# Values of two dilated groups projected in token order, their rows reordered by SBUF-to-SBUF transfers

### What does this kernel compute?

```python
h = rmsnorm(x, norm1[l])
proj = h @ w_in[l]
qa, ka, va, qb, kb, vb, gate_pre = jnp.split(proj, splits, axis=-1)
o_a = dilated_mixture(qa, ka, va)            # 3 groups of 4 heads of 64: (window, dilation) (128, 1), (512, 4), (2048, 16)
o_b = stick_breaking_attention(qb, kb, vb)   # 4 heads of 64
```

### What does the change do?

All tiles of values are projected with the tokens in order. For groups 1 and 2 the result goes from PSUM to a new buffer `v_rows`, and four transfers per tile, put in the SyncE queue, bring every fourth row of it to its place in `v`. Mixer A waits for these transfers before the products of groups 1 and 2 with the values.

```diff
+def sync_spread_rows(k, sp, st):
+    m, g, i, dil = st.m, st.g, st.i, ORDER[st.g]
+    n = P // dil
+    for sem, value in reached(k, [st.copied, *st.after]):
+        sp.wait_ge(sem, value)
+    for r in range(dil):
+        sp.engine.dma_start(m.v[i * n:(i + 1) * n, r, g * 256:(g + 1) * 256], m.v_rows[g - 1][r::dil, i, :]).then_inc(
+            k.loads["v_in"].sem, 16)
...
 def tensor_dil_values(k, pe, st):
...
     pe.wait_ge(k.drained[turned.bank].sem, turned.empty)
+    if g:
+        for sem, value in reached(k, [m.v_spread]):
+            pe.wait_ge(sem, value)
...
+    m.v_rows = [place(k, f"{tag}vr{i}", AT_WORK + 79 + 4 * i, [ST, 256]) for i in range(2)]
...
+    def keep_v_by_turns(g):
+
+        def evacuate(i, use):
+            k.v_moved += ORDER[g]
+            m.v_spread = (k.loads["v_in"], 16 * k.v_moved)
+            return [copy_out(k, use, m.v_rows[g - 1][:, i, :], k.bank[use.bank][:, 0:256], after=start),
+                    SpreadRows(m, g, i, emptied(k, use), start)]
+        return evacuate
+
     def project_v(name, g):
-        dil = ORDER[g] if g < 3 else 1
-        tiles = [slice(i * P, (i + 1) * P) if dil == 1 else slice(i, S, dil) for i in range(ST)]
-        return project_tokens(k, name, hx, tiles, keep_v(g))
+        tiles = [slice(i * P, (i + 1) * P) for i in range(ST)]
+        return project_tokens(k, name, hx, tiles, keep_v_by_turns(g) if g in (1, 2) else keep_v(g))
```

More of the change, by code:

```diff
@@ L328 @@
 LOADS = ("ident_in", "masks_in", "vectors_in", "lambda_in", "rows_in", "ctx_rows_in", "dft_in", "rope_in",
-         "gla_in", "raw_in0", "raw_in1", "rows_out")
+         "gla_in", "v_in", "raw_in0", "raw_in1", "rows_out")
 def set_up(nc, ins, out, counted):
@@ L346, in set_up @@
     k.bank = [k.psum[:, 512 * i:512 * (i + 1)] for i in range(8)]
-    k.turn, k.slabs, k.marks = 0, [], {}
+    k.turn, k.slabs, k.marks, k.v_moved = 0, [], {}, 0
     k.homes_taken, k.lodger = 0, [None, None]
@@ L1275, in vector_split_out @@
         k.drained[st.use.bank].sem, k.drained[st.use.bank].mark(dve, st.use.empty))
+SpreadRows = namedtuple("SpreadRows", "m g i copied after")
 DilScores = namedtuple("DilScores", "m n g i par keys use")
@@ L3429 @@
 SYNC = {
-    Prepare: sync_prepare, LoadRows: sync_load_rows, LoadDft: sync_load_dft, LoadRope: sync_load_rope,
+    Prepare: sync_prepare, SpreadRows: sync_spread_rows, LoadRows: sync_load_rows, LoadDft: sync_load_dft, LoadRope: sync_load_rope,
     LoadMasks: sync_load_masks, Store: sync_store,
```

### What does the profiler show before the change?

One profiled execution on the slowest core, in us unless ns is written; L12 is line 12 of the kernel. 1 busy time (PEld: TensorE's weight loads), 2 busy tenths in 40 slices (PEclk: granted clock), 3 DMA queues, 4 the chain that ended last, 5 costly groups with the idle time before them and its releaser, 6 DMA issues. The chain is left out here.

```text
span 4370.5 us, 53200 instructions
## 1 busy us (share of the span) xinstructions
PE 3885.2 (89%) x21486; PEld 3238.2 (74%) x21486; DVE 1482.1 (34%) x2791; ACT 1432.6 (33%) x2434; POOL 1408.4 (32%) x1236
## 2 busy tenths in 40 slices
PE   6999899999889999887878778999987778878999
PEld 5776788888668888665767667888865567767887
DVE  3422422243325222433444534111142344444113
ACT  3434333233443233333332223211132433333222
POOL 2313444443144444110322222332322023233443
PEclk9999999999989999886788888999999778879999
DMA  3122222221322322100111330221211011111332
GB/s 105 59 87 97 87 96 88 89 95 58 106 73 92 107 97 97 53 22 6 49 53 54 101 112 29 68 64 52 66 41 65 15 34 30 34 39 48 104 100 68
DMA packets 309688, 299.42 MB, mean 69 GB/s; under 512 B 5771, under 2 KB 306885, under 8 KB 308933
## 3 DMA queue, kind: packets, MB, share of 16 engines
q1 hardware_dynamic: 307392, 295.06, 20.9%
q10 hardware_dynamic: 2052, 0.95, 0.1%
HBM read 293.90 MB, written 2.10 MB: 68 GB/s over the span
## 5 line engine op out<-in xcount | busy, mean ns | idle before, releaser
L544 POOL TENSOR_TENSOR w_lo<-w_raw,w_hi 128x512 fp32r<-128x512 f32 (+1 forms) x928 | 1091.5, 1207 | 2458.4 <-ACT w_hi L186 2458.4
L704 PE MATMUL banks<-b_h,w_hi 128*128 128x512 f32 (+1 forms) x1728 | 637.2, 369 | 31.3 <-DVE b_h L2069 18.6
L706 PE MATMUL banks<-b_h,w_lo 128*128 128x512 f32 (+1 forms) x1728 | 619.2, 358 | 0.0
L705 PE MATMUL banks<-b_h,w_hi 128*128 128x512 f32 (+1 forms) x1728 | 618.7, 358 | 0.0
L186 ACT ACTIVATE w_hi<-w_raw 128x1024 fp32r<-128x1024 f32 (+1 forms) x480 | 421.5, 926 | 373.7 <-PE banks L706 301.7
L704 PE MATMUL banks<-a_h,w_hi 128*128 128x512 f32 (+1 forms) x1344 | 518.7, 386 | 12.5 <-POOL w_lo L544 8.7
L706 PE MATMUL banks<-a_h,w_lo 128*128 128x512 f32 (+1 forms) x1344 | 510.6, 380 | 0.0
L705 PE MATMUL banks<-a_h,w_hi 128*128 128x512 f32 (+1 forms) x1344 | 507.2, 377 | 0.0
L704 PEld LDWEIGHTS banks<-b_h,w_hi 128*128 128x128 f32 x1728 | 341.6, 198 | 101.9 <-issue 30.5
L705 PEld LDWEIGHTS banks<-b_h,w_hi 128*128 128x128 f32 x1728 | 342.5, 198 | 49.7 <-issue 2.3
L706 PEld LDWEIGHTS banks<-b_h,w_lo 128*128 128x128 f32 x1728 | 341.7, 198 | 48.6
(11 more groups left out here) (330 smaller groups left out, 6996.6 us busy)
## 6 DMA issues: line engine op xcount, KB each, us to landing
w_raw<-w_in SPq DMA_DIRECT2D x48, 1024.0 KB, 5.1
w_raw<-w_mod SPq DMA_DIRECT2D x48, 1024.0 KB, 5.2
w_raw<-w_up SPq DMA_DIRECT2D x44, 1024.0 KB, 5.1
w_raw<-w_ffn_in SPq DMA_DIRECT2D x40, 1024.0 KB, 5.1
w_raw<-w_in SPq DMA_DIRECT2D x40, 512.0 KB, 3.8
w_raw<-w_down SPq DMA_DIRECT2D x16, 1024.0 KB, 5.0
w_raw<-w_ffn_out SPq DMA_DIRECT2D x16, 768.0 KB, 4.3
w_raw<-w_ffn_out SPq DMA_DIRECT2D x16, 640.0 KB, 4.0
```

The costliest lines, as they stand in the source:

```text
L544: pool.engine.tensor_tensor(slab.home[1][:, flat], k.raw[slab.n % 2][:, flat], slab.home[0][:, flat].bitcast(F32), ALU.subtract).then_inc( ...
L704: nc.tensor.matmul(out, w_hi, x_hi, start=first, stop=False)
L705: nc.tensor.matmul(out, w_hi, x_lo, start=False, stop=False)
L706: return nc.tensor.matmul(out, w_lo, x_hi, start=False, stop=last)
```

### How long did it take before?

| | before |
|---|---|
| median of three runs | 4383.35 us |
| the profiled execution | 4371.79 us, span 4370.5 us |
| TensorE busy (products) | 3885.2 us, 89% of the span |
| VectorE, ScalarE, GpSimd busy | 1482.1, 1432.6, 1408.4 us |
| granted TensorE clock, mean | 0.914 of full speed |
| main DMA queue | 295.06 MB, 20.9% of 16 engines' time |
| chain that ended last | followed back only for its last part: PE 9%, DVE 1% |

### What was expected?

TensorE's order of products was taken to bound the kernel where the change acts: 4383.35 us, less 44.7 us for faster products, plus 3 us for waits, gives about 4342 us, range 4331 to 4360.

### Faster or slower?

Faster: a run takes 0.8% less time than it did.

| | before | after |
|---|---|---|
| median of the runs | 4381.28 us (4 runs, 4377.75 to 4386.64) | 4345.80 us (4 runs, 4341.04 to 4352.08) |
| ratio, 95% interval | | 0.992 [0.9907, 0.9932] |
| the profiled execution | 4371.79 us, span 4370.5 us | 4350.22 us, span 4348.9 us |
| granted TensorE clock, mean | 0.914 | 0.911 |

The kernel became 35.5 us faster (by the interval of the ratio, 29.8 to 40.7 us): less than the 41.7 us that the prediction forecast (44.7 - 3), with a time well inside its range. The two profiled executions differ by 21.6 us only. At the last product on `a_h`, the normed activations of the first block, in its second layer (1727.4 us before, 1694.3 us after), TensorE is 33.1 us ahead; the 11.5 us between 33.1 and 21.6 are lost behind it, where the two kernels do the same work.

A forecast was written before the change was run, and what follows sets the result against it.

The forecast's parts named there:

- the stride of the stationary operand: Value products of groups 1 and 2, both layers: 384 products fall from 0.233 to 0.117 us, 44.7 us leave TensorE.
- waits: TensorE's waits in all, for weight slabs, transfers and mixer B's pieces: 3 us allowed.
- When the load is asked for: SyncE queue: the slab after group 2 is requested only when group 1's last tile is copied out; load takes 5.1 us.
- What must be ready: After group 1: the slab's load and first split should just fit within group 2's four tiles, 11.2 us.
- The feared case: SyncE queue delays weight slabs and mixer A's value products some 15 us per slab, six slabs: about 4430 us; slower, chance 0.03.
- TensorE's new wait for the transfers themselves: Mixer A: only later products of groups 1 and 2, after all of group 0, wait for the 64 small transfers.
- Mixer B's pieces: Woven between the value tiles: they lose cover, yet began at once after a single fast tile (189.67 to 189.88 us).

### Why was the prediction right, and where its sum was off?

The prediction called the change faster, 4342 us with a range of 4331 to 4360; 4345.8 us was measured, 35.5 us below the kernel before. The time is 3.8 us off, the gain 6.2 us (41.7 forecast): the time came out nearer because the kernel before measured 4381.28 us beside the changed one, 2.1 us less than the 4383.35 us that the sum started from.

**Main cause: the stride of the stationary operand.** The prediction said that 384 products on tokens four elements apart run at 0.233 us each, would run at 0.117 us with the tokens in order, and that 44.7 us would leave TensorE. This held. The pace became 0.119 us; of the weight loads of the first of the three products the median fell from 250 to 188 ns, the slowest from 330 to 194 ns. With the strided read kept and the results sent through as many transfers of the same size, the kernel took 4382.29 us against 4381.99 us before: nothing is gained without the order. Take the stretch from the product just ahead of group 1's first tile to mixer A's first product with the values, in two kernels whose traces show no wait of TensorE there. With strided reads and transfers it is 57.80 us long in both layers, with ordered reads and the transfers put behind the weight load 35.71 us: 22.09 us each, 44.2 us in all.

That the distance of two products depends on the weight load as well as on the columns moved is stated in the Trainium skill, "TensorE: Matmul & The Clock Gate", section "Back-to-back issue gap"; the trace agrees, since the same 256 columns came at half the pace behind the slower loads. The Trainium skill, "SBUF — State Buffer", section "Door 1: The DMA port swizzle", says of SBUF's lines of 16 bytes that each access that crosses to a new line pays a penalty, and that "how far you can stride for free depends on dtype: 4 fp32". By the first of these every element of a stride of four fp32 is on a new line and pays, and the trace agrees that this stride is paid: 0.233 against 0.117 us. If the quoted figure is read as a stride of four that is free, the trace does not agree, and the measurement decides. That the lines are the reason no run here shows, since only strides of one and of four elements were run.

**The term that was mis-sized: waits.** The prediction allowed 3 us for waits of both layers together. They cost 9 to 12 us: the same stretch in the changed kernel is 41.99 and 41.26 us long in one profile and 42.02 and 38.47 us in another, against 35.71 us in each layer with group 1's transfers put behind the weight load. (41.99 + 41.26 - 71.42 = 11.8 us, 42.02 + 38.47 - 71.42 = 9.1 us.) Taking that delay away brought the kernel from 4344.48 to 4334.38 us on the same chip, 10.1 us. Three things were left out or taken wrongly:

- *When the load is asked for.* The prediction said: when group 1's last tile is copied out. That was done at 205.34 us, but the load was issued at 212.25 us, because the 16 transfers before it take SyncE's queue 0.66 us each. All of them came late, from 201.71 us on, since ScalarE had copied out the first two tiles only at 201.33 us, behind work of mixer B and the split of a weight slab. The prediction gave the transfers no time in the queue at all; it asked only who waits for them to land.
- *What must be ready.* It said that the load and the first part of its split should just fit. The gate products need only the first part, and they waited 0.56 us. But mixer A's first softmax step waits until GpSimd has ended the whole split, at 223.83 us, and TensorE stood 2.6 us for the exponentials behind it.
- *The clock.* No term stood for it. After that wait TensorE ran at 1.2 GHz for 6.4 us in the first layer; with the load on time it ran there at full clock without a gap. In the second layer, behind a wait of the same length, the fall followed in one of two profiles.

**What the prediction did not count on the other side.** Before the change, mixer A's first scores waited for the last copy of the values (0.61 us in the first layer), and the clock fell there for 3.4 us. In the new path the scores no longer wait for these copies, and both are gone: with strided reads and the transfers the stretch shrank from 60.00 to 57.80 and from 58.44 to 57.80 us, 2.8 us in all. In the kernel before (timeline of TensorE, and the window up to mixer A's first product with the values; the columns are the span, the busy us of TensorE, its weight loads, VectorE, ScalarE and GpSimd, the granted clock, DMA share and GB/s):

```profile
240.86 0.68 PE L1338 MATMUL banks<-a_qk 64*128 64x128 f32 x4 [0.61 <-DVE a_v L762]
...
236.00:249.88 13.88, 13.27 (x54) 10.89 (x53) 2.23 (x7) 2.14 (x9) 0.00 (x0) 0.88 0.00 1
```

The parts add up: 44.2 + 2.8 - 11.8 = 35.2 us, or 37.9 us with the other profile's 9.1 us; the times say 35.5 and 37.5 us. Without the late load it is 47.0 us by the traces and 47.6 us by the times. That they agree so closely is in part luck: the interval of the measured gain is some 5 us to either side.

**The other risks.** The feared case, a queue that delays six slabs by 15 us each, did not come: one slab per layer was late enough to be waited for, and cost up to 6.3 us. TensorE's new wait for the transfers themselves never showed in its list of waits, as forecast. Mixer B's pieces still began at once behind the faster tiles (190.54 to 190.75 us).

What stays open: with ordered reads and no transfers at all the stretch took 36.35 and 36.36 us, yet the kernel 4341.91 us. Its profile shows a fall of the clock in the second layer behind the stretch (0.72 on the mean of 30 us), over which its lead on the kernel before shrank by 6.0 us, with no wait of 2.6 us ahead of it; why it fell there is not shown. Where the clock falls in stretches that the change does not touch moves single executions by as much as the effect of the late load: of the 33.1 us by which the changed kernel's profile led at the end of the two layers, 21.6 us were left at the end of the program. The wait is shown by the traces and by the run that removed it, the clock's part only where it stood beside the wait.

### What carries over to other kernels?

The strided read of the stationary operand was paid in TensorE's pace here, 0.233 against 0.117 us a product, and not in any wait: look for two populations in the durations of the weight loads, and read the pace from the starts. The reordering went to transfers that nobody needs soon, and these cost nothing that the runs could tell from noise, except by what they held up: price a small transfer by the time that its queue is held, and put it behind the loads that are needed sooner. When a stretch in front of a join shrinks by 22 us, ask of everything that had slack against it, the next weight slab above all, whether it still has.

### What did the runs show of the hardware that was not expected?

A transfer of 32 KB from SBUF to SBUF lands 1.9 us after its issue, but 16 in a row hold SyncE's queue for 10.5 us; the view of the tile in the changed kernel (ns min/median/max) shows some 0.6 us for each:

```profile
L1338 SPq DMA_DIRECT2D a_v<-a_vr x64: 467/594/1392, 201.7 to 1069.2; - x64
...
DMA to landing us min/median/max: 1.8/1.9/2.9
```

And a wait of 2.6 us can cost about twice its length. Against the kernel with the transfers behind the load, the first layer of the changed kernel lost 41.99 - 35.71 = 6.3 us where the clock fell after it (0.56 us of this is the wait of the gate products), and the second layer of its other profile 38.47 - 35.71 = 2.8 us where it did not.
